# A two-layer decoder trunk: two of three down projections by seven half-depth products

### What does this kernel compute?

```python
def swiglu(x, w_gate, w_up, w_down):
    return (jax.nn.silu(x @ w_gate) * (x @ w_up)) @ w_down
...
        x = x + y
        x = x + swiglu(rms_norm(x, g_ffn[i]), w_gate[i], w_up[i], w_down[i])
    return rms_norm(x, g_final), jnp.stack(conv_states), jnp.stack(k_states), jnp.stack(v_states)
```

### What was edited?

The chunks become 8, 8 and 6 planes. The down projections of the first two chunks are worked in quads too: two output planes by a pair of tiles, over the 8 hidden planes of the chunk in two halves, by seven products of four matmuls each. The twelve quads go pair of tiles by pair of tiles. VectorE adds the running value of a bank to X seven times in a quad and makes four sums of hidden tiles for each pair; GpSimd makes four sums of weights for each two output planes. The sums of the hidden tiles take the place of HS, which is therefore kept in DRAM and read back after each of these down projections. All hidden planes and all down weights are fp16 instead of bf16. The last chunk stays plain and has 6 planes instead of 8.

```diff
...
-FF_GROUPS = [list(range(0, 6)), list(range(6, 14)), list(range(14, 22))]
+FF_GROUPS = [list(range(0, 8)), list(range(8, 16)), list(range(16, 22))]
...
+SEVEN = (0, 1)
+DOWN_QUADS = [(mp, p) for p in range(NPR) for mp in range(NCH // 2)]
+DOWN_ORDER = ["u1", "v1", "u4", "u2", "v2", "w", "u3"]
+def down_order():
+    out = []
+    for n, quad in enumerate(DOWN_QUADS):
+        for what in DOWN_ORDER:
+            if what != "u4":
+                out.append((what,) + quad)
+            elif n:
+                out.append((what,) + DOWN_QUADS[n - 1])
+    return out + [("u4",) + DOWN_QUADS[-1]]
...
     Bscr = Bscr_t.ap()
...
     SB = mk("SB", [NCH, NT], BF16, "S", 0)
...
+    def down_set(gi, mp):
+        return (FF_GROUPS[gi][-1] // 2 + 1 + mp // 2) % 2
...
-            return (WF if piece[0] in ("gate", "up") else WR)[:, n % NW]
+            return (WF if piece[0] in ("gate", "up", "down") else WR)[:, n % NW]
...
+            def tile_sum_ready(gi, p, what):
+                pe.wait_ge(*at("hsum", l, p, what))
+                if gi and what != 3:
+                    pe.wait_ge(*at("hback%d" % p, l, max(g for g in SEVEN if g < gi)))
...
                 if nxt:
                     step_head("up", *nxt)
+            def down_product(gi, what, mp, p):
+                key = (l, gi, mp, p)
+                (a0, a1), (b0, b1) = tiles[p], tiles[p + NPR]
+                n = a1 - a0
+                w1, w2 = weight("down", l, gi, 2 * mp), weight("down", l, gi, 2 * mp + 1)
+                sums, hs = WS[:, down_set(gi, mp), mp % 2], HS[l, p]
+                j = FF_GROUPS[gi][0]
+                first = what in ("w", "u1", "v1")
+                if first:
+                    last_read = {"w": "w", "u1": "u4", "v1": "v2"}[what]
+                    bank[("down_" + what[0],) + key] = take(("down_part",) + key + (last_read,))
+                b = bank[("down_" + what[0],) + key]
+                if what == "u1":
+                    pe.wait_ge(*at("prod", l, j + 3, p))
+                    lhs, rhs = w1[:, 0:4], SF[:, 0:4, a0:a1]
+                elif what == "w":
+                    pe.wait_ge(*at("prod", l, j + 7, p))
+                    lhs, rhs = w1[:, 4:8], SF[:, 4:8, a0:a1]
+                elif what == "v1":
+                    pe.wait_ge(*at("dsum", l, gi, p, 1))
+                    pe.wait_ge(*at("dwsum", l, gi, mp, 1))
+                    lhs, rhs = sums[:, 0], hs[:, 0]
+                elif what == "u2":
+                    pe.wait_ge(*at("down_part", *key, "u1"))
+                    pe.wait_ge(*at("dsum", l, gi, p, 2))
+                    pe.wait_ge(*at("dwsum", l, gi, mp, 2))
+                    lhs, rhs = sums[:, 1], hs[:, 1]
+                elif what == "v2":
+                    pe.wait_ge(*at("down_part", *key, "v1"))
+                    pe.wait_ge(*at("dwsum", l, gi, mp, 4))
+                    pe.wait_ge(*at("prod", l, j + 7, p + NPR))
+                    lhs, rhs = sums[:, 2], SF[:, 4:8, b0:b1]
+                elif what == "u3":
+                    pe.wait_ge(*at("down_part", *key, "u2"))
+                    pe.wait_ge(*at("dsum", l, gi, p, 3))
+                    pe.wait_ge(*at("dwsum", l, gi, mp, 3))
+                    lhs, rhs = w2[:, 0:4], SF[:, 0:4, b0:b1]
+                else:
+                    pe.wait_ge(*at("down_part", *key, "u3"))
+                    pe.wait_ge(*at("dsum", l, gi, p, 4))
+                    lhs, rhs = w2[:, 4:8], hs[:, 2]
+                for k in range(4):
+                    mm = e.matmul(ps[:, b, 0:n], lhsT=lhs[:, k, :], rhs=rhs[:, k, :], start=first and k == 0,
+                                  stop=k == 3, skip_group_check=not first)
+                mm.then_inc(*done("down_" + what, *key))
             for gi, grp in enumerate(FF_GROUPS):
...
                     return ("prod", l, grp[jj], ti)
-                if gi < 2:
+                if gi in SEVEN:
+                    for what, mp, p in down_order():
+                        down_product(gi, what, mp, p)
+                elif gi < 2:
                     for m in range(NCH):
                         w = weight("down", l, gi, m)
                         for ti in BY_PAIR:
-                            project_add("down", ready, SB, tiles, (l, gi), ng, ti, [m], lambda m, w=w: w)
...
         def ffn(l, tiles, late_norm, next_norm, mixer):
             def hidden_free(gi, ti):
-                if gi > 0:
+                if gi - 1 in SEVEN:
+                    dve.wait_ge(*at("down_u4", l, gi - 1, NCH // 2 - 1, ti % NPR))
+                elif gi > 0:
                     dve.wait_ge(*at("down_ps", l, gi - 1, NCH - 1, ti))
+            def hidden_sum(gi, p, what):
+                hs = HS[l, p]
+                (a0, a1), (b0, b1) = tiles[p], tiles[p + NPR]
+                j = FF_GROUPS[gi][0]
+                if what == 1:
+                    dve.wait_ge(*at("up_u4", l, FF_GROUPS[gi][-1] // 2, p))
+                    dve.wait_ge(*at("hsave%d" % p, l))
+                    dve.wait_ge(*at("prod", l, j + 3, p + NPR))
+                    out, one, less = hs[:, 0], SF[:, 0:4, b0:b1], SF[:, 0:4, a0:a1]
+                elif what == 2:
+                    dve.wait_ge(*at("dsum", l, gi, p, 1))
+                    dve.wait_ge(*at("prod", l, j + 7, p + NPR))
+                    out, one, less = hs[:, 1], SF[:, 4:8, b0:b1], hs[:, 0]
+                elif what == 3:
+                    dve.wait_ge(*at("dsum", l, gi, p, 1))
+                    dve.wait_ge(*at("prod", l, j + 7, p + NPR))
+                    out, one, less = SF[:, 0:4, b0:b1], SF[:, 4:8, b0:b1], SF[:, 0:4, b0:b1]
+                else:
+                    dve.wait_ge(*at("dsum", l, gi, p, 2))
+                    dve.wait_ge(*at("prod", l, j + 7, p))
+                    out, one, less = hs[:, 2], SF[:, 4:8, a0:a1], hs[:, 1]
+                e.tensor_tensor(out=out, in0=one, in1=less, op=ALU.subtract).then_inc(*done("dsum", l, gi, p, what))
+            def add_down(gi, before, what, mp, p):
+                key = (l, gi, mp, p)
+                m = 2 * mp + (what in ("u4", "v1", "u3"))
+                c0, c1 = tiles[p if what in ("u1", "w", "u4") else p + NPR]
+                dve.wait_ge(*at(*before))
+                if what in ("w", "u3", "v2"):
+                    dve.wait_ge(*at("down_part", *key, {"w": "u1", "u3": "v1", "v2": "u2"}[what]))
+                dve.wait_ge(*at("down_" + what, *key))
+                e.tensor_tensor(out=X[:, m, c0:c1], in0=X[:, m, c0:c1], in1=ps[:, bank[("down_" + what[0],) + key], 0:c1 - c0],
+                                op=ALU.add).then_inc(*done("down_part", *key, what))
             def plain(jp, p):
                 for no in range(4 * p, 4 * p + 4):
...
                                 op=ALU.mult).then_inc(*done("prod", l, j, ti))
...
                 add_part("sum22", "copy22", "gate", "22", "u3", jp, p)
                 add_part("sum22", "copy22", "up", "22", "u3", jp, p)
                 multiply(gi, "11", jp, p)
...
+                    hidden_sum(gi, 0, 1)
                 multiply(gi, "12", jp, p)
+                if last and p == 1:
+                    hidden_sum(gi, 0, 2)
+                    hidden_sum(gi, 0, 4)
             for gi, grp in enumerate(FF_GROUPS):
...
+                          ("down_add", l, gi - 1, NCH - 1, LAST_X))
+                if gi in SEVEN:
+                    sums = [(1, 2), (1, 3), (1, 4), (2, 1), (2, 2), (2, 3), (2, 4)]
+                    for what, mp, p in down_order():
+                        add_down(gi, before, what, mp, p)
+                        if what == "u3" and sums:
+                            hidden_sum(gi, *sums.pop(0))
+                elif gi < 2:
                     for m in range(NCH):
                         for ti in BY_PAIR:
                             x_add("down", (l, gi), before, tiles, m, ti)
...
+        if kind == "down" and piece[2] in SEVEN:
+            return ("down_u4" if piece[3] % 2 else "down_w",) + piece[1:3] + (piece[3] // 2, NPR - 1)
...
+            elif any(jp in (FF_GROUPS[g + 1][0] // 2, FF_GROUPS[g + 1][0] // 2 + 1) for g in SEVEN):
+                g = max(g for g in SEVEN if FF_GROUPS[g + 1][0] // 2 <= jp)
+                pool.wait_ge(*at("down_u4", l, g, 2 * (jp - FF_GROUPS[g + 1][0] // 2) + 1, NPR - 1))
...
+        def down_sums(l, gi, mp):
+            last = FF_GROUPS[gi][-1] // 2
+            pool.wait_ge(*at("up_u4", l, last if mp >= 2 else last - 1, NPR - 1))
+            sums = WS[:, down_set(gi, mp), mp % 2]
+            n1, n2 = PIECE_NO["down", l, gi, 2 * mp], PIECE_NO["down", l, gi, 2 * mp + 1]
+            pool.wait_ge(*at("w%d" % (n1 % NW), n1))
+            pool.wait_ge(*at("w%d" % (n2 % NW), n2))
+            w1, w2 = WF[:, n1 % NW], WF[:, n2 % NW]
+            e.tensor_tensor(out=sums[:, 0], in0=w2[:, 0:4], in1=w2[:, 4:8],
+                            op=ALU.add).then_inc(*done("dwsum", l, gi, mp, 1))
+            pool.wait_ge(*at("dwsum", l, gi, mp, 1))
```

(60 more changed lines are left out.)

### What does the profiler show before the change?

One profiled execution on the slowest core, in us unless ns is written; L12 is line 12 of the kernel. 1 busy time (PEld: TensorE's weight loads), 2 busy tenths in 40 slices (PEclk: granted clock), 3 DMA queues, 4 the chain that ended last, 5 costly groups with the idle time before them and its releaser, 6 DMA issues.

```text
span 1431.5 us, 27446 instructions; the slowest of 8 cores (1424.1 to 1431.5 us)
## 1 busy us (share of the span) xinstructions
PE 1376.4 (96%) x8774; PEld 813.1 (57%) x8774; DVE 856.5 (60%) x1611; ACT 619.3 (43%) x1246; POOL 369.8 (26%) x465
## 2 busy tenths in 40 slices
PE   5899999999999999999999999989999999999997
PEld 1345555666666666666656444445666666666655
DVE  2766554876556554455577467766655665455655
ACT  3522223444305540255445678763430553045565
POOL 1000001043034412433101222224304530335115
PEclk9999999999999999999999999999999999999999
DMA  9549334031232222223534888876132223222225
GB/s 185 137 61 151 45 45 60 1 60 16 38 52 31 38 47 36 30 38 52 63 29 64 146 132 131 133 112 103 15 46 45 33 44 52 38 30 46 38 78 188
DMA packets 63977, 96.25 MB, mean 67 GB/s; under 512 B 15808, under 2 KB 31808, under 8 KB 63808
## 3 DMA queue, kind: packets, MB, share of 16 engines
q0 software_dynamic: 46848, 70.96, 32.9%
q1 hardware_dynamic: 16992, 23.54, 6.8%
HBM read 153.16 MB, written 14.30 MB: 117 GB/s over the span
## 4 chain that ended last, share of the span: by engine, by line
PE 87%; DMA 4%; DVE 3%; issue 2%; ACT 2%; SPq 2%; POOL 0%; DVEq 0%; ACTq 0%; POOLq 0%
PE ps L603 36%; PE ps L530 25%; PE ps L513 10%; PE ps L735 7%; PE ps L554 4%; DMA WR<-wp 2%; SPq L1523 2%; DMA SNK<-sinks 1%; PE ps L797 1%; PE ps L802 1%; PE ps L762 1%; PE ps L491 1%; DVE H L1114 1%; DMA X<-xT 1%; PE ps L703 1%
## 5 line engine op out<-in xcount | busy, mean ns | idle before, releaser
L530 PE MATMUL ps<-SB,WR 128*128 128x374 bf16 (+7 forms) x2496 | 391.2, 318 | 3.4 <-DMA WR<-wp 2.7
L530 PEld LDWEIGHTS ps<-SB,WR 128*128 128x128 bf16 x2496 | 240.4, 97 | 151.2 <-issue 6.4
L1170 DVE TENSOR_TENSOR X<-X,ps 128x374 f32<-128x374 f32 (+7 forms) x336 | 177.8, 532 | 161.7 <-PE ps L530 161.7
L1500 POOL DMA_DIRECT2D WR<-wp x178 | 94.6, 533 | 577.5 <-PE ps L603 201.3
L603 PE MATMUL ps<-HF,WF 128*128 128x352 f16 (+2 forms) x1440 | 241.1, 316 | 0.2 <-ACT U L940 0.2
L940 ACT ACTIVATE G<-ps 128x352 f32<-128x352 f32 (+2 forms) x180 | 84.6, 473 | 278.2 <-PE ps L603 257.4
L513 PE MATMUL ps<-H,WR 128*128 128x448 bf16 (+1 forms) x960 | 191.6, 357 | 9.3 <-DVE H L1114 8.7
L1202 DVE TENSOR_TENSOR G<-G,ps 128x352 f32<-128x352 f32 (+2 forms) x180 | 90.9, 530 | 165.2 <-PE ps L603 107.8
L603 PEld LDWEIGHTS ps<-HF,WF 128*128 128x128 f16 x1440 | 139.1, 97 | 82.8 <-issue 1.4
L603 PE MATMUL ps<-HS,WS 128*128 128x352 f16 (+2 forms) x960 | 158.1, 317 | 0.1
L513 PEld LDWEIGHTS ps<-H,WR 128*128 128x128 bf16 x960 | 93.6, 98 | 106.1 <-issue 21.8
(11 more groups left out here) (123 smaller groups left out, 1460.4 us busy)
## 6 DMA issues: line engine op xcount, KB each, us to landing
WR<-wp POOLq DMA_DIRECT2D x162, 256.0 KB, 5.0
WF<-wp POOLq DMA_DIRECT2D x80, 256.0 KB, 4.3
X<-xT SPq DMA_DIRECT2D x8, 448.0 KB, 11.6
X<-xT SPq DMA_DIRECT2D x4, 896.0 KB, 20.3
Bscr<-REP SPq DMA_DIRECT2D x1, 3072.0 KB, 35.3
WR<-wp POOLq DMA_DIRECT2D x16, 192.0 KB, 4.0
WA<-wp POOLq DMA_DIRECT2D x8, 256.0 KB, 9.4
X<-xT SPq DMA_DIRECT2D x8, 225.0 KB, 8.6
```

The costliest lines, as they stand in the source:

```text
L530: mm = e.matmul(ps[:, b, 0:n], lhsT=w[:, k, :], rhs=src[:, k, c0:c1], start=k == 0, stop=k == npl - 1)
L1170: e.tensor_tensor(out=X[:, m, c0:c1], in0=X[:, m, c0:c1], in1=ps[:, bank[(kind,) + key + (m, ti)], 0:c1 - c0], op=ALU.add).then_inc(*done( ...
L1500: e.dma_start(out=ring[:, n % NW, 0:npl, :], in_=wp[stored, :, 0:npl * 128].rearrange("p (k n) -> p k n", n=128)).then_inc(*landed("w%d" % ...
```

### How fast was the old version?

| | before |
|---|---|
| median of 3 runs | 1432.77 us |
| profiled execution | 1433.04 us |
| its span, slowest core (core 0) | 1431.5 us |
| spans of the 8 cores | 1424.1 to 1431.5 us |
| mean granted TensorE clock | 0.992 to 0.996 |
| TensorE matmul (PE) busy | 1376.4 us, 96%, 8774 matmuls |
| VectorE (DVE) busy | 856.5 us, 60% |
| ScalarE (ACT) busy | 619.3 us, 43% |
| GpSimd (POOL) busy | 369.8 us, 26% |
| chain that ended last | PE 87%, DMA 4%, DVE 3%, issue 2%, ACT 2% |

### What happened to the run time?

The changed kernel is slower. Its runs took 1457.41, 1458.42, 1475.80 and 1543.69 us, against 1432.43 to 1434.09 us of the kernel before. Two cores in the third run and one die in the fourth ran at a lower granted clock (0.97, and 0.91 to 0.93), and the fourth is left out of the ratio. What follows goes by the profiled execution, which took 1457.41 us (24 us more than before), its slowest core 1455.9 us.

The account below looks back on a forecast made before the run. TensorE, busy for 96% of the span, was taken to bound the kernel; 30.2 us of matmuls saved against 18 us of waits left a gain of 12 to 18, taken as 16: 1417 us, range 1404 to 1433.

Parts of the forecast that it names:

- the planes that move from the last chunk to the first cost the same in either: Chunks of each layer: planes moved out of the last chunk save there what they add in the first; no net cost.
- down to about VectorE's pace: Last chunk of layer 0, now six planes a tile: TensorE comes down to about VectorE's pace, a loss of 3 us.
- The gain of the matmuls: Down projections in quads: 96 matmuls go in each layer, at 165 and 150 ns, saving 15.8 + 14.4 = 30.2 us.
- the sums of hidden tiles between the quads: Seven sums between quads, 0.85 us each; product u2 waits 0.1 to 0.3 us for each, some 5 us over four chunks.
- the way into a stage of seven products: First quad: u2 waits until VectorE has finished the last multiplies, 1 us each, 4 in all.
- the way out of it: Last quads: last gate and up loads go out late, eight weight sums follow; 1.5 us each, 6 in all.
- The strongest other way: Reading HS back delays next gate/up weights: 10 us per crossing, 80 in all, about 1480 us; slower by over 2%: 0.03.

### Why was the prediction wrong?

The prediction was 1417 us, a gain of 16; the kernel took 1457 us, 24 more than before (21 by the medians of the cores' spans). By the medians of the cores 29.6 us of matmuls were saved, 31.2 us of waits came within the seven products, and 18.3 us were lost on the new order of the chunks. So the seven products gave nothing, and the loss is that of the order.

**The main cause is the new order of the chunks.** With chunks of 8, 8 and 6 planes, fp16 and plain down projections, none of the seven products, the kernel took 1.0152 times the time before, 21.7 us more. In the changed kernel the two planes that left the last chunk of each layer cost 15.2 and 14.4 us of matmuls in the chunks where they went, and gave back 5.6 and 5.7 us where they came from: 18.3 us lost. (The kernel with the new order alone lost 21.3 us; 3.1 of them fell in the key and value projections behind, which took 22.1 us instead of 19.0 and 19.1 in the changed kernel.) The prediction's step "the planes that move from the last chunk to the first cost the same in either" is the one that failed. In the first chunks TensorE sets the pace, and a plane costs its matmuls. In the last chunk of layer 0 TensorE was just ahead of a loop through all three engines: VectorE scales the planes of one tile and adds the products of the next, then makes the pair sum of squares, TensorE the sum of squares, ScalarE the root. One turn is 10.3 us: 7.3 us of VectorE's work from the first scaled planes to the pair sum, and 3.0 us from there over TensorE and ScalarE to the next scaled planes. Before, a tile took TensorE 10.7 us, and the loop hid behind it. With six planes TensorE has 8.2 us of work, and the tile took 10.3, with the new order alone and in the changed kernel alike (757.43 to 767.73 us). The prediction saw that TensorE would come "down to about VectorE's pace" and put 3 us on it, for layer 0 alone; measured, it is 18.3 us in both layers, 9.6 of them in layer 0. It compared busy times (VectorE is busy for 8.77 us of a tile), and a loop of dependent steps can be longer than the busy time of any engine in it, here 10.3 against 8.77 us.

That VectorE's work is in the loop was shown by halving the columns of its adds in the last chunk: the tile of layer 0 fell from 10.3 to 9.3 us, and the last stages together by 7.2 us, 4.9 of them in the last down projections of layer 0, without a matmul less (a part of it by a clock that fell less often). That the PSUM bank held for the root isn't the cause was shown by freeing it: the wait moved to the sum of squares, and the time didn't fall. In layer 1 the half adds gave only 1.5 us; there it is shown that the two planes give back 5.7 us of 14.4, and TensorE waits at the same two places, but not which step sets the pace. Part of the loss is clock: in the last stages the granted clock was 1.00 before and 0.98 and 0.97 in the changed kernel.

**The gain of the matmuls was right in count and nearly in price.** 192 went. The price of 165 and 150 ns was 158.6 and 149.5, so 29.6 us and not 30.2; the 165 ns were busy time that held pauses.

**The waits within the seven products were sized too small.** This error is about as large as that of the order. The prediction set 5 us for the sums of hidden tiles between the quads, 4 for the way into a stage of seven products and 6 for the way out of it, 15 in all; measured, it is 15.8, 11.7 and 3.7 us, 31.2 in all. Against the kernel with the new order alone, the changed kernel has 0.2 us less in the chunks of layer 0 and 1.5 us more in those of layer 1. With the sums of hidden tiles cut to one column the chunks were 20.5 us shorter and the kernel 1.0019 times the time before, so the sums make two thirds of it. The prediction counted 28 of them between the quads and left out that two more of each chunk (0.85 us each) stand ahead of the last multiplies, so that each stage was entered with a wait of 2.0 to 2.2 us on core 0, where it had set 1; and it left out that the clock can fall behind that wait (below). It also took the sums at the 0.85 us of a pair sum at the end of layer 0, where GpSimd is idle. Here GpSimd makes the weight sums at the same moment. The way out was sized too large and for another reason: in the trace the one wait there is 0.8 us, for the add ahead of the last product, the next gates start at once, and the gate and up stage behind takes 107.0 us as before (106.9) in layer 0 and 101.4 against 100.4 us in layer 1.

VectorE in the second stage of seven products of layer 0, two sums of hidden tiles with GpSimd at work and one without (start, length):

```profile
581.07 1.88 DVE L1283 TENSOR_TENSOR HS<-SF,HS 128x1496 f16<-128x1496 f16 x1
...
586.95 1.51 DVE L1283 TENSOR_TENSOR SF<-SF 128x1496 f16<-128x1496 f16 x1
...
592.43 0.93 DVE L1283 TENSOR_TENSOR HS<-SF,HS 128x1496 f16<-128x1496 f16 x1
```

GpSimd in the same stretch:

```profile
581.00 1.15 POOL L1628 TENSOR_TENSOR WF<-WF 128x512 f16<-128x512 f16 x1
582.11 1.85 POOL L1620 TENSOR_TENSOR WS<-WF 128x512 f16<-128x512 f16 x1
...
586.51 1.15 POOL L1628 TENSOR_TENSOR WF<-WF 128x512 f16<-128x512 f16 x1
```

The sum that began 0.07 us after GpSimd's operation ended 0.8 us behind it, about its own length, and GpSimd's next took 1.85 us instead of 1.15: one works while the other stands. TensorE waited 1.26 and 0.87 us behind these two sums and 0.29 us behind the third. "SBUF — State Buffer" of the Trainium skill, in "SBUF: two separate sides", says that VectorE's operation with two inputs in SBUF and GpSimd's reading one take the same port pair as an exclusive lock for the whole instruction; the trace agrees, with 1.88 against 0.93 us.

**The strongest other way was not what happened.** It set the loss on reading HS (the sums of the tiles for gate and up) back from DRAM, which would delay the weights, 10 us at each crossing. With the old order of the chunks and seven products in the middle one alone, HS is saved and read back too, and the kernel took 1.0020 times the time before, with the following gate and up stage within 0.2 us of its length before.

### What carries over to other kernels?

Moving work between stages costs what the stage it goes to pays and saves only what the stage it leaves can give: before counting matmuls as saved, read from the trace the time of one full turn of the loop through the other engines, not their busy share. Where TensorE waits for an answer from VectorE after each product, every operation queued ahead of that answer is a wait, also with VectorE at 67% over the span. Count those at the entry of the stage too, and ask which engine shares a port with it at that moment. A wait that names a buffer shows where the time stands, and freeing the buffer tells whether it is the cause.

### What did the hardware show that was not expected?

A wait of 2 us at full pace could cost a second time. In layer 0's second down projection TensorE stood for 2.08 us, to 576.12, and then four matmuls of 374 columns, 0.64 us apart a group elsewhere, took 1.16 us from start to start:

```profile
576.12 1.36 PE L700 MATMUL ps<-HS,WS 128*128 128x374 f16 x4 [2.08 <-DVE X L1294]
577.28 1.45 PE L700 MATMUL ps<-SF,WS 128*128 128x374 f16 x4
578.52 2.61 PE L700 MATMUL ps<-SF,WF 128*128 128x374 f16 x12
```

The same stretch in windows: from and to, length, busy time and number of instructions of TensorE, its weight loads, VectorE, ScalarE and GpSimd, then the granted clock, and the DMA share and GB/s:

```profile
576.10:578.80 2.70, 2.68 (x9) 1.32 (x10) 0.66 (x2) 0.00 (x0) 1.36 (x2) 0.52 1.01 125
578.80:580.90 2.10, 2.10 (x12) 1.22 (x11) 1.39 (x3) 0.00 (x0) 1.96 (x2) 0.81 0.40 73
583.00:590.00 7.00, 5.46 (x34) 3.20 (x35) 6.26 (x11) 0.00 (x0) 4.38 (x4) 1.00 0.01 2
```

That is the lower level of 1.2 GHz for about 3 us, and then 2.4 GHz again. The same wait of 2.08 us in the first down projection, to 409.41, was followed by a clock of 1.00. Each of the 8 cores enters four such stages, and in 11 of these 32 entries the clock fell (0.79 from 2 to 10 us after the start of the stage, against 1.00 in the other 21). The mean clock of the cores is 0.985 to 0.991 here and was 0.992 to 0.996 before. "TensorE: Matmul & The Clock Gate" of the Trainium skill, in "What's actually happening", says that the clock is set by how busy the engine has been recently; the trace agrees in that the clock fell behind a wait, and shows that the same wait can pass without it.

And a sum of one column isn't always short beside GpSimd: in the kernel with the hidden sums cut, one took 0.81 us where others took 0.15 us. It began at 409.08, within an operation of GpSimd from 408.72 to 409.87, and ended at 409.89. On every core it went so with six to eight of the 48 sums: each began within an operation of GpSimd and ended 0.01 to 0.02 us behind it.

```profile
409.08 0.81 DVE L1283 TENSOR_TENSOR HS<-SF,HS 128x1 f16<-128x1 f16 x1
```

GpSimd in that stretch:

```profile
408.72 1.15 POOL L1621 TENSOR_TENSOR WS<-WF 128x512 f16<-128x512 f16 x1 [3.71 <-DMA WF<-wp]
```

So that experiment did not take the whole cost of the sums away, and 20.5 us is its lower bound.
